# Moving the peer_u transpose conversion from the key/value projection into the MoBA attention heads, and issuing each head's loads one head earlier

## What was changed

The conversion leaves the key/value stage. In the attention stage each of the 128 slots (8 MoBA heads, 16 query tiles) converts one chunk of 128 experts at the first item of its query tile; its load is issued two slots ahead. The transposes go into banks 3 and 7, and one of the two evictions goes to VectorE, the other to ScalarE. The loads of a head's keys, values and queries (and for stick-breaking heads a memset) are now called before the head that runs ahead of it.

```diff
--- before.py
+++ after.py
@@ -486,19 +486,11 @@
         pK = [self.banks[2 + i] for i in range(4)]
         nexp = self.nexp_chunks
         bk = self.banks
-        conv_per_tile = (nexp + self.nkt - 1) // self.nkt
-        NUF = 5 * conv_per_tile
-        ufc = [self.sb("ufc%d" % i, [128, D], F32) for i in range(NUF)]
-        utc = [self.sb("utc%d" % i, [128, 8, 128], BF16) for i in range(4)]
-        u3c = self.peer_u.t.rearrange("(i e) d -> i e d", e=128)
-
         def xsub(cb, j):
             return "xnT%d/t%d" % (cb, j)
 
         def s0(tt, i):
             S.dma(xt[tt % 3][:], V(xa[tt], "xall"), eng="sp")
-            for ci in range(tt * conv_per_tile, min(nexp, (tt + 1) * conv_per_tile)):
-                S.dma(ufc[ci % NUF][:], V(u3c[ci], "peer_u"), eng="sp")
 
         def s1(tt, i):
             b = tt % 2
@@ -544,17 +536,6 @@
                     else:
                         S.copy(kb[:], pk[:], eng="act")
                     S.dma(V(kt4[cc][:, ch * 512:(ch + 1) * 512], "KT"), kb[:], eng="act")
-            for ci in range(tt * conv_per_tile, min(nexp, (tt + 1) * conv_per_tile)):
-                n = cnt["conv"]
-                cnt["conv"] += 1
-                for hf in range(2):
-                    pt = bk[6 + hf]
-                    for k in range(4):
-                        c = hf * 4 + k
-                        S.tr(pt[:, k * 128:(k + 1) * 128], ufc[ci % NUF][:, c * 128:(c + 1) * 128], self.ident_f[:])
-                    S.copy(utc[n % 4][:, hf * 4:(hf + 1) * 4, :],
-                           pt.v(pt.t[:].rearrange("p (k e) -> p k e", e=128)), eng="act")
-                S.dma(V(self.UT.t[ci], "UT"), utc[n % 4][:], eng="act")
 
         skew(S, list(range(self.nkt)), [s0, None, s1, s2, s3])
         S.ts(kmT[:], kmT[:], 1.0 / 256.0, ALU.mult)
@@ -606,25 +587,64 @@
         pR = self.banks[4]
         pO = [self.banks[5], self.banks[6]]
         pTr = V(self.banks_bf[4].t[:, 512:640], "bank4")
-        nload = 0
-        do_sb = self.upto >= 4 or self.upto == 3
-        for mixer in ([1] if self.upto == 3 else ([0] if self.upto == 4 else [0, 1])):
-            for hp in range(4):
-                for hh in range(2):
-                    mh = mixer * 8 + hp * 2 + hh
-                    lb = nload % 2
-                    nload += 1
-                    kt_, va_, qt_ = ktb[lb], vab[lb], qtb[lb]
-                    S.dma(kt_[0:DH, :], V(self.KT.t[mh][:, 0:nkt * 128], "KT"), eng="sp")
-                    S.dma(va_[:, :, 0:DH], V(self.VS.t[0:nkt * 128, mh * DH:(mh + 1) * DH].rearrange("(t p) d -> p t d", p=128), "VS"), eng="sp")
-                    qall = tuple("%s/m%d" % (qt_.name, mm_) for mm_ in range(ns))
-                    S.dma(V(qt_.t[0:DH, :], qall), V(self.QT.t[mh][:, 0:ncol], "QT"), eng="sp")
-                    if mixer == 1:
-                        S.memset(V(qt_.t[64:128, :], qall), 0.0, eng="dve")
-                    if mixer == 1:
-                        self.sb_head(kt_, va_, qt_, hh, sbm, e_sb, sp_bf, t1, w_bf, R_sb, osb, pz, pC, pR, pO)
-                    else:
-                        self.moba_head(mh, kt_, va_, qt_, hh, osb, pz, pO, t1, w_bf, pTr)
+        nexp = self.nexp_chunks
+        mixers = [1] if self.upto == 3 else ([0] if self.upto == 4 else [0, 1])
+        n_conv_slots = 8 * ns
+        cps = (nexp + n_conv_slots - 1) // n_conv_slots
+        NUF = 4 * cps
+        ufc = [self.sb("ufc%d" % i, [128, D], F32) for i in range(NUF)]
+        utc = [self.sb("utc%d" % i, [128, 8, 128], BF16) for i in range(4)]
+        u3c = self.peer_u.t.rearrange("(i e) d -> i e d", e=128)
+        cbank = [self.banks[3], self.banks[7]]
+        conv_n = [0]
+
+        def conv_issue(sg):
+            if sg >= n_conv_slots:
+                return
+            for ci in range(sg * cps, min(nexp, (sg + 1) * cps)):
+                S.dma(ufc[ci % NUF][:], V(u3c[ci], "peer_u"), eng="sp")
+
+        def conv_do(sg):
+            for ci in range(sg * cps, min(nexp, (sg + 1) * cps)):
+                n = conv_n[0]
+                conv_n[0] += 1
+                for hf in range(2):
+                    pt = cbank[hf]
+                    for k in range(4):
+                        c = hf * 4 + k
+                        S.tr(pt[:, k * 128:(k + 1) * 128], ufc[ci % NUF][:, c * 128:(c + 1) * 128], self.ident_f[:])
+                    S.copy(utc[n % 4][:, hf * 4:(hf + 1) * 4, :],
+                           pt.v(pt.t[:].rearrange("p (k e) -> p k e", e=128)), eng="act" if hf else "dve")
+                S.dma(V(self.UT.t[ci], "UT"), utc[n % 4][:], eng="act")
+
+        self.conv_issue, self.conv_do = conv_issue, conv_do
+        heads = [(mixer, hp, hh) for mixer in mixers for hp in range(4) for hh in range(2)]
+
+        def load_head(idx):
+            mixer, hp, hh = heads[idx]
+            mh = mixer * 8 + hp * 2 + hh
+            kt_, va_, qt_ = ktb[idx % 2], vab[idx % 2], qtb[idx % 2]
+            S.dma(kt_[0:DH, :], V(self.KT.t[mh][:, 0:nkt * 128], "KT"), eng="sp")
+            S.dma(va_[:, :, 0:DH], V(self.VS.t[0:nkt * 128, mh * DH:(mh + 1) * DH].rearrange("(t p) d -> p t d", p=128), "VS"), eng="sp")
+            qall = tuple("%s/m%d" % (qt_.name, mm_) for mm_ in range(ns))
+            S.dma(V(qt_.t[0:DH, :], qall), V(self.QT.t[mh][:, 0:ncol], "QT"), eng="sp")
+            if mixer == 1:
+                S.memset(V(qt_.t[64:128, :], qall), 0.0, eng="dve")
+
+        load_head(0)
+        if 0 in mixers:
+            conv_issue(0)
+            conv_issue(1)
+        for idx, (mixer, hp, hh) in enumerate(heads):
+            mh = mixer * 8 + hp * 2 + hh
+            kt_, va_, qt_ = ktb[idx % 2], vab[idx % 2], qtb[idx % 2]
+            if idx + 1 < len(heads):
+                load_head(idx + 1)
+            if mixer == 1:
+                self.sb_head(kt_, va_, qt_, hh, sbm, e_sb, sp_bf, t1, w_bf, R_sb, osb, pz, pC, pR, pO)
+            else:
+                self.moba_head(mh, kt_, va_, qt_, hh, osb, pz, pO, t1, w_bf, pTr, hidx=idx)
+            if hh == 1:
                 for m in range(ns):
                     ob = otb[m % 2]
                     S.tr(pTr, osb[:, m, :], self.ident_bf[:])
@@ -922,7 +942,7 @@
 
         skew(S, items, [stA, stB, stB2, stC])
 
-    def moba_head(self, mh, kt_, va_, qt_, hh, osb, pz, pO, t1, w_bf, pTr):
+    def moba_head(self, mh, kt_, va_, qt_, hh, osb, pz, pO, t1, w_bf, pTr, hidx=0):
         S = self.S
         h = mh
         slope = 2.0 ** (-(h + 1))
@@ -982,6 +1002,9 @@
                 gate1(m + 1)
             if g == 0 and m + 1 < self.ns:
                 gate2(m + 1)
+            if g == m:
+                self.conv_issue(hidx * self.ns + m + 2)
+                self.conv_do(hidx * self.ns + m)
 
         def stB(it, i):
             m, g = it
```

## The program it belongs to

```python
def reference(x, ...):
    xn = rmsnorm(x, norm1_g)
    q_a, k_a, v_a, q_b, k_b, v_b, gate_a, gate_b = split(xn @ w_in)
    y_a = merge(moba_attention(q_a, k_a, v_a)) @ w_out_moba        # 8 heads of 64, blocks of 256,
    y_b = merge(stick_breaking_attention(q_b, k_b, v_b)) @ w_out_sb  # top 3 blocks and the own one
    h = x + (sigmoid(gate_a) * y_a + sigmoid(gate_b) * y_b) @ w_mix_out
    h = h + peer_ffn(rmsnorm(h, norm2_g), ..., peer_u, peer_v)     # gelu(x . u_e) * g_e * v_e
    return rmsnorm(h, final_norm_g)
```

## Where the time went without the edit

| | |
|---|---|
| median of 3 runs | 9571.08 us (9563.85 to 9641.95) |
| the profiled execution's own time | 9595.68 us |
| its span, slowest core | 9594.1 us |
| busy, share of the span | PE 58%, VectorE 55%, ScalarE 42% |
| granted TensorE clock, 600 to 1200 us | 0.84 to 0.85 |
| granted TensorE clock, 2000 to 2800 us | 0.71 to 0.73 |
| ScalarE eviction, 128x512 f32 to bf16 | 586 ns |
| VectorE, 128x512 from PSUM with one more operand | 692 ns |
| issue to landing, median: keys, values, queries, key means | 8.1, 15.0, 14.6, 4.3 us |
| MoBA heads, start to start of the first and last | 1506.1 and 2410.8 us (129 us a head) |

### Profiler output for the unedited kernel

The page is one execution under the profiler, slowest core; times in us unless marked ns, Lnnn a source line. Parts: engine busy times, 40 slices in busy tenths (PEclk is TensorE's granted clock), DMA queues, the critical chain, the costliest instruction groups (busy, mean ns, idle before and its releaser), DMA issues.

```text
span 9594.1 us, 186776 instructions; the slowest of 8 cores (9541.0 to 9594.1 us)
## 1 busy us (share of the span) xinstructions
PE 5568.4 (58%) x48617; PEld 3728.1 (39%) x49216; DVE 5294.0 (55%) x11222; ACT 3999.1 (42%) x7761; POOL 14.3 (0%) x25
## 2 busy tenths in 40 slices
PE   5577753556556566565665111114865956857758
PEld 3344432445444444344442111112543534534435
DVE  5511112334368788787884588887356365364463
ACT  2244432556578788787883100002122222222222
POOL 0000000000000000000000000000000000000000
PEclk8788875677689999998998555555777978978879
DMA  5355559310100000000006100002754845746647
GB/s 122 120 177 175 176 152 117 39 24 13 23 14 12 13 11 2 13 12 13 2 2 174 27 1 1 1 1 78 221 162 132 276 130 173 234 132 216 192 131 252
DMA packets 587965, 902.04 MB, mean 94 GB/s; under 512 B 228784, under 2 KB 253488, under 8 KB 580656
## 3 DMA queue, kind: packets, MB, share of 16 engines
q1 hardware_dynamic: 339840, 460.03, 16.8%
q10 hardware_dynamic: 235520, 377.59, 12.6%
q0 software_dynamic: 11568, 52.43, 4.2%
HBM read 833.17 MB, written 142.67 MB: 102 GB/s over the span
## 4 chain that ended last, share of the span: by engine, by line
PE 38%; DVE 26%; issue 14%; ACT 10%; DMA 9%; DVEq 1%; ACTq 1%; another core or an unknown queue 1%; SPq 1%; POOL 0%; POOLq 0%
PE bank L145 36%; ACT e_sb L158 3%; DVE P2c L162 3%; DVE eqc L162 3%; ACT w_bf L158 3%; DMA AT<-otb 2%; DMA KT<-ksb 2%; DVE sg L194 2%; DMA UT<-utc 2%; DVE oh L162 2%; PE bank L149 1%; DVE R_sb L162 1%; DVEq L234 1%; DVE i L744 1%; DVE i L739 1%
## 5 line engine op out<-in xcount | busy, mean ns | idle before, releaser
L162 DVE TENSOR_TENSOR h_bf<-a_sb,G_all 128x256 bf16<-128x256 f32 x1024 | 615.2, 601 | 1423.9 <-PE bank L145 1366.7
L145 PE MATMUL bank<-sp_bf,ones_bf 128*128 128x128 bf16 (+2 forms) x7616 | 969.9, 246 | 677.4 <-DVE R_sb L162 581.0
L145 PE MATMUL bank<-vb,h_bf 128*128 128x512 bf16 x3864 | 1043.3, 386 | 110.5 <-issue 42.2
L145 PE MATMUL bank<-xn2T,ut 128*128 128x256 bf16 x8192 | 1098.6, 279 | 1.9 <-ACT G_all L183 1.9
L158 ACT ACTIVATE a_sb<-bank 128x256 f32<-128x256 f32 x1024 | 393.1, 384 | 1585.6 <-PE bank L145 1541.6
L145 PE MATMUL bank<-qtb,ktb 128*128 128x128 bf16 x8704 | 968.6, 243 | 107.6 <-ACT qtb L183 89.2
L145 PEld LDWEIGHTS bank<-sp_bf,ones_bf 128*128 128x128 bf16 x7616 | 593.1, 99 | 1040.1 <-issue 847.7
L145 PEld LDWEIGHTS bank<-xn2T,ut 128*128 128x128 bf16 x8192 | 818.1, 100 | 337.1 <-issue 44.2
L158 ACT ACTIVATE w_bf<-t 128x512 bf16<-128x512 f32 x1216 | 749.8, 617 | 301.0 <-DVE bsm L184 136.1
L178 DVE SCALAR_TENSOR_TENSOR t<-bank,t 128x512 f32<-128x512 f32 x1088 | 752.7, 692 | 116.1 <-DVE t L162 3.2
L145 PE MATMUL bank<-vab,w_bf 128*128 128x65 bf16 (+1 forms) x8704 | 697.4, 207 | 189.9 <-DVE selb L191 106.1
(11 more groups left out here) (167 smaller groups left out, 7077.3 us busy)
## 6 DMA issues: line engine op xcount, KB each, us to landing
ut<-UT SPq DMA_DIRECT2D x1024, 256.0 KB, 4.0
vb<-VB ACTq DMA_DIRECT2D x1024, 256.0 KB, 4.2
ufc<-peer_u SPq DMA_DIRECT2D x128, 512.0 KB, 5.5
xt<-xall SPq DMA_DIRECT2D x64, 512.0 KB, 4.5
UT<-utc ACTq DMA_DIRECT2D x128, 256.0 KB, 2.6
VB<-peer_v POOLq DMA_DIRECT2D x8, 4096.0 KB, 43.1
SG<-sg ACTq DMA_DIRECT2D x16, 1024.0 KB, 3.9
VS<-vsb ACTq DMA_DIRECT2D x64, 256.0 KB, 2.3
```

The source lines that it names most:

```text
L145: return self.op("pe", lambda e: e.matmul(out.ap, lhsT.ap, rhs.ap, start=start, stop=stop), reads=[lhsT, rhs] + ([] if start else [out]), ...
L162: return self.op(eng, lambda e: e.tensor_tensor(out.ap, in0.ap, in1.ap, op), reads=[in0, in1], writes=[out])
```

## Timing with the edit

The kernel now needs 3.5% more time.

The changed kernel takes 9942.8 us (median of 10 runs, 9896.01 to 10107.43) against 9610.1 us of the kernel before (10 runs): a ratio of 1.0352, 95% interval 1.0311 to 1.0393. The prediction was 9770 us.

A forecast was written before the change was run, and what follows sets the result against it. Slots were taken to be set by VectorE's gate chain with few items, by the items with many; after the change the two add up. 9571 - 375 + 460 + 120 = 9776 us; predicted 9770 us, between 9560 and 9960.

The forecast's parts named there:

- the key/value stage 375 us of gain: Key/value projection stage: without the peer_u conversion's transposes and idle TensorE it takes an estimated 600 us, 375 us less.
- about 7 us + 0.63 us for each of m items: MoBA slots: gate and items follow one another, 185 us a head against some 125 before, 460 us in all.
- The alternative on the other side: MoBA slots, boundaries, projections: ScalarE's wait costs 200 us, boundaries 40, projections save 400; 9411 us; faster by over 1%: 0.14.
- 5 to 10 us at each of 16 boundaries, 120 us in all: Head boundaries: key-mean loads queue behind three large loads, stick-breaking memsets wait for a load just begun; 120 us more.
- The second step that failed: First MoBA heads: the forecast has no term for the conversion's transfers sharing DMA engines with peer_v's casting loads.
- The predicted sum: Whole kernel: -375 us in the key/value stage, +460 us in the MoBA slots, +120 us at head boundaries.

## Looking back

### Why the prediction was right on the direction and too low on the size

The kernel took 9943 us where 9770 were predicted and 9610 measured before; the range, up to 9960, just holds it. The main cause of the slowdown is the order of instructions inside a MoBA slot. VectorE's eviction of a converted chunk stands behind the gate's chain of some fifteen small operations; ScalarE's eviction writes the same buffer and waits for it, 353 us over the MoBA heads (329.6 + 23.1); and all later exponentials stand behind ScalarE's eviction. TensorE in turn waited 362 us for exponentials, before 17 us. With the conversion called ahead of the gate, and nothing else changed, the kernel took 9589 us, the time of the kernel before (ratio 0.9982, interval 0.9948 to 1.0016), where the changed kernel takes 9943 us (1.0352). With both evictions on ScalarE it took 9645 us (mean of the two runs that a ratio counts), despite 75 us of added work there. So the added transposes, evictions and stores are the smaller part: some 12 us a head stayed with the conversion ahead of the gate (163.3 us a head, against 151.1 us with the loads reordered and the conversion left where it was). In the profiled executions that order also came with a higher granted clock in MoBA heads 2 to 7, 0.79 against 0.69 on core 4 (0.70 before the change); its share of the 354 us between the two kernels is not separated from that of the waits.

Step by step:

- The prediction gave the key/value stage 375 us of gain, the TensorE transposes and their waits for ScalarE. Measured: 371 us on core 4, and 358 to 388 us there in the five further traces with the transposes gone. Right. A part of it on this core is the clock, which the prediction did not count: the projections that are left take 507 us at a granted clock of 0.88, before 575.5 us at 0.76.
- It gave each slot about 7 us + 0.63 us for each of m items, because gate and items follow one another, 60 us a head and 460 in all (eight heads of 60 would be 480). Measured: a slot with 12 items (m = 11) takes 13.3 us, the formula gives 13.9; from the second head on a head takes 209.9 us in the changed kernel against 151.1 us with the loads reordered alone, so 58.8 us are the conversion's. Right in mechanism and in the difference. Both levels, 185 and 125 us a head, were too low, since a head takes 141.5 us even in the kernel before from one key load to the next.
- The alternative on the other side was that three score buffers absorb most of ScalarE's wait. TensorE's own 362 us of waiting for exponentials refute it; in the slot with 12 items it stood still for 3.39 us.
- The first step that failed is "5 to 10 us at each of 16 boundaries, 120 us in all", the price of calling each head's loads one head earlier. The mechanism was right, the size was not: it treated the first head as one more boundary. With the loads reordered alone the kernel took 1.0198 times as long as before (interval 1.0154 to 1.0243), 190 us by that ratio and 167 us on core 4. There the first use of the key means came 88 us later, the seven heads after the first took 9.6 us more each, and the stick-breaking heads 23 us more; the first head itself gave some 11 us back. The 88 us are read from SyncE's queue: the query load of head 1, which held it for 86 us (121 us in the changed kernel), now stands in front of head 0's key means.
- The second step that failed is one that the prediction put at nothing: the first MoBA heads run while the casting loads of peer_v are on their way, and the moved conversion now stores and loads through the same DMA engines. With the conversion moved alone, the MoBA heads took 76 us more than their 55 us a head explain, and the excess lay in the first two; ScalarE waited 136 us in the first head for stores of UT to land (five waits, the longest 34.5 us), each store waiting for the one before it because they share a buffer name. The Trainium skill, page "DMA: Bandwidth & Descriptors", section "Issuing engines are not separate DMA queues", says that the DMAs that different engines start run on the same 16 DMA engines and interleave. The trace agrees: with the conversion moved alone, the stores issued by ScalarE land in 2.0 us at the median and in up to 41.5 us beside the loads that GpSimd issued.

The predicted sum was +205 us. The measured terms on core 4 are -371 us in the key/value stage, +440 us in the slots (8 heads at 55 us, from the conversion moved alone), +76 us more in the first heads (the 516 us that this run adds to the MoBA part, less the 440) and +167 us for the loads: +312 us. So of the 107 us between the two sums 76 are the missing term and 47 the boundaries, and the other two terms give back 16. Mix and PEER took 37 us more on this core, which brings it to 349 of its 365 us; 16 us are left over. Those 37 us are not explained; over all profiled executions mix and PEER took 4499 to 4569 us on this core, whatever was changed.

The view that the order in SyncE's queue alone set the late start fell too. With the key means loaded first, head 0 began 100 us sooner and ended at the same time (508.7 us after the start of the stage, 510.5 before that edit), and the kernel took 9942 us. With the loads called at the middle of a head it took 9771 us, yet heads 0 and 1 gained only 60 us: while peer_v is being cast, work that starts sooner waits for its transfers instead. How much of the 136 us of waits for stores would go if each store of UT had a name of its own was not tried.

### What to carry to other kernels

When work is put into another loop's free time, look at where each of its instructions lands in every engine's program order, and what is queued in front of it. A second engine takes half of the evictions for nothing only if its half is not behind a chain that the first engine's next step must then wait for; calling the inserted work ahead of that chain cost no instruction and was worth 350 us here. And a load that is called earlier than its buffer comes free is no prefetch: it only stands in the queue ahead of loads that are needed now. Calling the loads one head earlier, with nothing else changed, made this kernel 2% slower (9763 us against 9599 us).

### What was not expected of the hardware

- One DMA instruction held its engine's queue for most of the time until its data landed. On core 4 of the changed kernel the query load of a head (256 KB) occupied SyncE's queue for 10.6 us at the median of 16 (14.6 us to landing), and for 120.8 us beside the casting loads of peer_v; the key load (1024 KB) occupied it for 0.45 us. The query load stands right behind the key and the value load (1024 KB each) in every run, so whether it is held by its own transfer or by theirs is open. The page of the Trainium skill cited above calls the time that it takes to start a DMA "usually small relative to the DMA itself" (same section). For the query load the measurement differs: 10.6 us of 14.6 us.
- The granted clock of the key/value stage was 0.76 on core 4 and 0.76 to 0.85 over the eight cores before (400 to 1360 us); without the fp32 transposes and TensorE's idle time before them it was 0.88 on core 4 and 0.80 to 0.88 over the cores (400 to 960 us). 1.0 is 2.4 GHz and 0.5 is 1.2 GHz; the figures are means of stretches at the two levels. In the trace with the conversion called ahead of the gate, where this stage is the same, it was 0.93 to 0.95, so it varies between executions. No run took the transposes out without the waits, so which of the two did it is open.
- The granted clock of a stretch differed with the order of the same instructions. In one profiled execution of each, over MoBA heads 2 to 7 it was 0.69 to 0.70 on all eight cores of the changed kernel and 0.78 to 0.80 with the conversion called ahead of the gate, the same instructions on the same engines; with both evictions on ScalarE it was 0.75 to 0.76. What does it is open, and TensorE's waits for exponentials are not the whole of it: in the kernel before, where TensorE waited only 17 us for exponentials, it was 0.67 to 0.71.
